# The fourth layer of a four-layer block: hand-set order of work replaced by a list for each engine

**Profile.** One profiled execution on the slowest core, in us unless ns is written; L12 is line 12 of the kernel. 1 busy time (PEld: TensorE's weight loads), 2 busy tenths in 40 slices (PEclk: granted clock), 3 DMA queues, 4 the chain that ended last, 5 costly groups with the idle time before them and its releaser, 6 DMA issues. The chain is left out here.

```text
span 943.5 us, 14626 instructions
## 1 busy us (share of the span) xinstructions
PE 893.7 (95%) x5540; PEld 761.3 (81%) x5540; DVE 626.1 (66%) x1152; ACT 493.3 (52%) x915; POOL 76.6 (8%) x87
## 2 busy tenths in 40 slices
PE   4999999999999999899999999998999899889788
PEld 3867679999988788667899999886789678679666
DVE  4788986555564578876655556446798777887563
ACT  4456855545454344774544445334656755445651
POOL 3000000000000000000000000004580000220010
PEclk9999999999999999999999999998999999989999
DMA  8764044655666575324555566656744145534101
GB/s 331 205 203 155 24 135 154 184 185 182 193 219 191 158 227 181 113 90 123 190 179 180 183 189 232 193 151 189 247 135 135 62 128 184 152 98 130 46 1 45
DMA packets 96789, 148.71 MB, mean 158 GB/s; under 512 B 6272, under 2 KB 59680, under 8 KB 96592
## 3 DMA queue, kind: packets, MB, share of 16 engines
q1 hardware_dynamic: 94512, 140.50, 47.2%
q10 hardware_dynamic: 1296, 4.87, 1.5%
q0 software_dynamic: 912, 2.41, 1.0%
HBM read 146.71 MB, written 1.05 MB: 157 GB/s over the span
## 5 line engine op out<-in xcount | busy, mean ns | idle before, releaser
L1205 DVE TENSOR_TENSOR w_lo<-w_raw,w_hi 128x1024 fp32r<-128x1024 f32 (+1 forms) x261 | 309.8, 1207 | 123.2 <-ACT w_hi L743 118.7
L743 ACT ACTIVATE w_hi<-w_raw 128x1024 fp32r<-128x1024 f32 (+1 forms) x261 | 266.4, 1040 | 139.6 <-DMA w_raw<-in_w_gate_up 53.2
L1995 PE MATMUL ps<-w_hi,hT_lo 128*128 128x512 f32 (+3 forms) x448 | 176.2, 393 | 9.9 <-DVE w_lo L1205 4.7
L1995 PE MATMUL ps<-hT_hi,w_lo 128*128 128x256 f32 x640 | 181.4, 283 | 0.0
L1996 PE MATMUL ps<-hT_hi,w_hi 128*128 128x256 f32 x640 | 181.1, 283 | 0.0
L1997 PE MATMUL ps<-hT_lo,w_hi 128*128 128x256 f32 x640 | 181.1, 283 | 0.0
L1997 PE MATMUL ps<-w_lo,hT_hi 128*128 128x512 f32 (+3 forms) x448 | 171.2, 382 | 0.0
L1996 PE MATMUL ps<-w_hi,hT_hi 128*128 128x512 f32 (+3 forms) x448 | 170.9, 381 | 0.0
L1995 PEld LDWEIGHTS ps<-hT_hi,w_lo 128*128 128x128 f32 x640 | 122.9, 192 | 0.4 <-DVE w_lo L1205 0.4
L1996 PEld LDWEIGHTS ps<-hT_hi,w_hi 128*128 128x128 f32 x640 | 122.9, 192 | 0.0
L1997 PEld LDWEIGHTS ps<-hT_lo,w_hi 128*128 128x128 f32 x640 | 122.9, 192 | 0.0
(11 more groups left out here) (234 smaller groups left out, 1208.3 us busy)
## 6 DMA issues: line engine op xcount, KB each, us to landing
w_raw<-in_w_gate_up SPq DMA_DIRECT2D x176, 256.0 KB, 4.4
w_raw<-in_w_down SPq DMA_DIRECT2D x44, 512.0 KB, 3.6
w_raw<-in_w_in_e SPq DMA_DIRECT2D x38, 512.0 KB, 4.8
w_raw<-in_w_qkv_o SPq DMA_DIRECT2D x24, 512.0 KB, 3.7
w_raw<-in_w_in_o SPq DMA_DIRECT2D x20, 512.0 KB, 3.7
w_raw<-in_w_out_e SPq DMA_DIRECT2D x16, 512.0 KB, 3.4
w_raw<-in_w_out_o SPq DMA_DIRECT2D x16, 512.0 KB, 3.6
w_raw<-in_w_in_e SPq DMA_DIRECT2D x8, 268.0 KB, 5.0
```

What stands on the lines that cost most here:

```text
L743: n.activation(w_hi[:, u % RING, 0:size], w_raw[:, u % RING, 0:size], ACT.Copy).then_inc(hi_ready, 1)
L1205: v.tensor_tensor(w_lo[:, u % RING, 0:size], w_raw[:, u % RING, 0:size], w_hi[:, u % RING, 0:size].bitcast(F32), ALU.subtract).then_inc(lo ...
L1995: m.matmul(o, lhs[1], rhs[0], start=start, stop=False)
```

**Timings so far.**

| what | value |
|---|---|
| time of the profiled execution | 945.42 us |
| its span | 943.5 us |
| TensorE (PE) busy, share of the span | 893.7 us, 95% |
| VectorE (DVE) busy | 626.1 us, 66% |
| ScalarE (ACT) busy | 493.3 us, 52% |
| GpSimd (POOL) busy | 76.6 us, 8% |
| mean granted TensorE clock | 0.986 |
| mean of one low half of a unit (line 1205) | 1207 ns |
| fourth layer, stretch 840.5 to 879.5 us: PE busy | 38.98 of 39.00 us |

**Computes.**

```python
cq, ckv, kpe, qd, kd, vd, gate = _split(rmsnorm(x, norm) @ w_in, SPLIT_O)   # 256, 128, 32, 512, 512, 512, 1024
q  = (rmsnorm(cq, g_cq) @ w_cq_b).reshape(B, S, 8, 96)
kv = (rmsnorm(ckv, g_ckv) @ w_ckv_b).reshape(B, S, 8, 128)
kc = concatenate([kv[..., :64], broadcast(kpe)], -1);  v_c = kv[..., 64:]
qc, kc = rotate_last_32(rmsnorm(q, gq_c)), rotate_last_32(rmsnorm(kc, gk_c))
oc = softmax(qc @ kc.T / sqrt(96)) @ v_c                                     # 8 heads, "MLA"
qd, kd = rotate_first_16(rmsnorm(qd, gq_d)), rotate_first_16(rmsnorm(kd, gk_d))  # 4 heads, two halves each
od = (softmax(q1 @ k1.T / 8) - lam * softmax(q2 @ k2.T / 8)) @ vd            # 4 heads of width 128
od = rmsnorm(od, g_sub_d) * (1 - lam_init)
x  = x + (concatenate([oc, od], -1) * silu(gate)) @ w_out
```

**Patch.** The step order of the fourth layer is written as four lists, PE_3, ACT_3, DVE_3 and POOL_3, and each engine walks its own. The squares of the four sets of heads go to places of their own in the buffer of transposed rows (squares_of) instead of one shared scratch; their sums have places of their own too. The power for the MLA queries and keys is split in two calls, one for each. The values' chunk (w_in_o_2b) accumulates in the other pair of banks. The factors of a pair of heads are made together. Each gate chunk is copied out by ScalarE and VectorE, half each.

```diff
-for _name, _banks in [("w_in_o_2", (0, 2, 0)), ("w_cq_b_2", (2, 0)), ("w_ckv_b_2", (2, 0)), ("w_in_o_2b", (0,)),
+for _name, _banks in [("w_in_o_2", (0, 2, 0)), ("w_cq_b_2", (2, 0)), ("w_ckv_b_2", (2, 0)), ("w_in_o_2b", (2,)),
...
+PE_3 = [("unit", 1, 0), ("unit", 1, 1), ("unit", 1, 2), ("unit", 1, 3), ("unit", 2, 0), ("F", 0), ("unit", 2, 1),
+        ("unit", 2, 2), ("unit", 2, 3), ("F", 1), ("unit", 3, 0), ("unit", 3, 1), ("prep", 0), ("prep", 1),
+        ("unit", 4, 0), ("prep", 2), ("unit", 5, 0), ("S", 0), ("unit", 5, 1), ("unit", 5, 2), ("S", 1),
+        ("unit", 5, 3), ("prep", 3), ("T", 0, 0), ("unit", 6, 0), ("unit", 6, 1), ("S", 2), ("T", 0, 1),
+        ("unit", 6, 2), ("T", 1, 0), ("unit", 6, 3), ("T", 1, 1), ("PV", 0), ("S", 3), ("prep", 4), ("unit", 7, 0),
+        ("T", 2, 0), ("PV", 1), ("prep", 8), ("prep", 5), ("unit", 7, 1), ("prep", 9), ("T", 2, 1), ("S", 4),
+        ("unit", 7, 2), ("PV", 2), ("T", 3, 0), ("T", 3, 1), ("S", 5), ("prep", 6), ("PV", 3), ("T", 4, 0),
+        ("unit", 7, 3), ("prep", 10), ("T", 4, 1), ("ODSUM",), ("prep", 7), ("prep", 11), ("S", 6), ("T", 5, 0),
+        ("PV", 4), ("OF",), ("T", 5, 1), ("S", 7), ("PV", 5), ("out", 0, 0), ("T", 6, 0), ("T", 6, 1), ("out", 0, 1),
+        ("T", 7, 0), ("T", 7, 1), ("PV", 6), ("PV", 7), ("out", 0, 2), ("out", 0, 3)]
+
+ACT_3 = [("take", 0), ("LAMX",), ("hi", 2, 0), ("hi", 2, 1), ("hi", 2, 2), ("hi", 2, 3), ("hi", 3, 0), ("hi", 3, 1),
+         ("take", 1), ("hi", 4, 0), ("SQ", "qd"), ("LH", 0), ("hi", 5, 0), ("hi", 5, 1), ("hi", 5, 2), ("take", 2),
+         ("SQ", "kd"), ("LH", 1), ("hi", 5, 3), ("take", 3), ("hi", 6, 0), ("hi", 6, 1), ("hi", 6, 2), ("D", 0),
+         ("take", 4), ("SQ", "qc"), ("D", 2), ("E", 0, 0), ("E", 0, 1), ("hi", 6, 3), ("E", 1, 0), ("take", 5),
+         ("SQ", "kc"), ("C", 0, 0), ("E", 1, 1), ("hi", 7, 0), ("C", 0, 1), ("E", 2, 0), ("E", 2, 1), ("hi", 7, 1),
+         ("hi", 7, 2), ("C", 1, 0), ("gt", 6, 0), ("hi", 7, 3), ("hi", 8, 0), ("C", 1, 1), ("hi", 8, 1), ("OD", 0),
+         ("D", 4), ("C", 2, 0), ("D", 8), ("E", 3, 0), ("E", 3, 1), ("hi", 8, 2), ("C", 2, 1), ("OD", 1),
+         ("hi", 8, 3), ("hi", 9, 0), ("E", 4, 0), ("E", 4, 1), ("C", 3, 0), ("OD", 2), ("C", 3, 1), ("D", 6),
+         ("E", 5, 0), ("OD", 3), ("E", 5, 1), ("C", 4, 0), ("gt", 7, 0), ("D", 10), ("C", 4, 1), ("SILU",),
+         ("E", 6, 0), ("E", 6, 1), ("C", 5, 0), ("C", 5, 1), ("OH", 0), ("MH", 4), ("OH", 1), ("E", 7, 0),
+         ("E", 7, 1), ("MH", 5), ("C", 6, 0), ("C", 6, 1), ("C", 7, 0), ("C", 7, 1), ("hi", 9, 1), ("MH", 6),
+         ("hi", 9, 2), ("MH", 7), ("hi", 9, 3)]
+
+DVE_3 = [("take", 0), ("LAMD",), ("GT",), ("LS",), ("lo", 2, 0), ("lo", 2, 1), ("lo", 2, 2), ("lo", 2, 3),
+         ("lo", 3, 0), ("LAMS",), ("LSC",), ("take", 1), ("lo", 3, 1), ("lo", 4, 0), ("RED", "qd"), ("LL", 0),
+         ("lo", 5, 0), ("lo", 5, 1), ("SCL", "qd"), ("take", 2), ("ROT", "qd"), ("RED", "kd"), ("lo", 5, 2),
+         ("LL", 1), ("take", 3), ("SCL", "kd"), ("ROT", "kd"), ("take", 4), ("KCAT",), ("RED", "qc"), ("lo", 5, 3),
+         ("X", 0, 0), ("X", 0, 1), ("lo", 6, 0), ("D", 1), ("SC", 0, 0), ("SC", 0, 1), ("SCL", "qc"), ("X", 1, 0),
+         ("lo", 6, 1), ("take", 5), ("lo", 6, 2), ("D", 3), ("X", 1, 1), ("lo", 6, 3), ("SC", 1, 0), ("RED", "kc"),
+         ("GN", "qc"), ("X", 2, 0), ("X", 2, 1), ("SC", 1, 1), ("SCL", "kc"), ("ROT", "qc"), ("lo", 7, 0),
+         ("gt", 6, 1), ("SC", 2, 0), ("GN", "kc"), ("ROT", "kc"), ("lo", 7, 1), ("X", 3, 0), ("X", 3, 1), ("D", 5),
+         ("SC", 2, 1), ("lo", 7, 2), ("SC", 3, 0), ("SC", 3, 1), ("X", 4, 0), ("D", 9), ("lo", 7, 3), ("X", 4, 1),
+         ("lo", 8, 0), ("SC", 4, 0), ("SC", 4, 1), ("lo", 8, 1), ("lo", 8, 2), ("X", 5, 0), ("X", 5, 1),
+         ("SC", 5, 0), ("gt", 7, 1), ("ODMS",), ("SC", 5, 1), ("D", 7), ("DG",), ("X", 6, 0), ("X", 6, 1), ("D", 11),
+         ("lo", 8, 3), ("MP", 4), ("ON", 0), ("ON", 1), ("OL", 0), ("SC", 6, 0), ("ML", 4), ("SC", 6, 1),
+         ("X", 7, 0), ("OL", 1), ("X", 7, 1), ("MP", 5), ("SC", 7, 0), ("SC", 7, 1), ("ML", 5), ("MP", 6), ("MP", 7),
+         ("ML", 6), ("ML", 7), ("lo", 9, 0), ("lo", 9, 1), ("lo", 9, 2), ("lo", 9, 3)]
+
+POOL_3 = [("POW", "lora"), ("POW", "qd"), ("POW", "kd"), ("POW", "qc"), ("POW", "kc"), ("ODP",), ("ODG",)]
...
+    lora_ss, lora_rs = small[:, 248:252], small[:, 252:256]
...
+    CHUNK_3 = {1: ("w_in_o_2", 1), 2: ("w_in_o_2", 2), 3: ("w_cq_b_2", 0), 4: ("w_ckv_b_2", 0), 5: ("w_in_o_2", 3),
+               6: ("w_in_o_2", 4), 7: ("w_in_o_2", 5), 8: ("w_out_o_2", 0), 9: ("w_out_o_2", 1)}
+    DENSE_3 = {0: (DENSE["w_in_o_2"],), 1: (DENSE["w_in_o_2"] + 1,), 2: (DENSE["w_in_o_2"] + 2,),
+               3: (DENSE["w_cq_b_2"], DENSE["w_cq_b_2"] + 1), 4: (DENSE["w_ckv_b_2"], DENSE["w_ckv_b_2"] + 1),
+               5: (DENSE["w_in_o_2b"],)}
+
+    def unit_3(c, k):
+
+        return FIRST[CHUNK_3[c]] + k
+
+    def dest_3(c):
+
+        if c in (3, 4):
+            buf, n = (lo_q, 768) if c == 3 else (lo_kv, 1024)
+            return [(d, buf, lo, w) for d, (lo, w) in zip(DENSE_3[c], cut(0, n))]
+        return [(DENSE_3[c][0], z3, *COLS["w_in_o_2"][0][3 if c == 5 else c])]
+
+    SQ_3 = {"qd": (16, 1024, HD), "kd": (20, 1024, HD), "qc": (8, 1536, MLA_D), "kc": (16, 1536, MLA_D)}
+    AT_3 = {"qd": 0, "kd": 16, "qc": 32, "kc": 48}
+
+    def squares_of(name):
+
+        b, n, w = SQ_3[name]
+        flat = reg[:, b:b + n // T, :].rearrange("p b t -> p (b t)")
+        return flat.rearrange("p (t h d) -> p t h d", t=NT, d=w)
+
+    def heads_of(name):
+
+        return {"qd": heads(z3[:, :, 416:928]), "kd": heads(z3[:, :, 928:1440]), "qc": heads(lo_q, MLA_D), "kc": kcat}[name]
...
-        power("lora", hrs[:, 0:4], hss[:, 0:4], 4)
-        power("qd", hrs[:, 4:20], hss[:, 4:20], 16)
-        power("kd", hrs[:, 20:36], hss[:, 20:36], 16)
-        power("mla", hrs[:, 0:32], hss[:, 0:32], 32)
+        for what, *at in POOL_3:
+            if what == "POW" and at[0] == "lora":
+                power("lora", lora_rs, lora_ss, 4)
+            elif what == "POW":
+                lo = AT_3[at[0]]
+                power(at[0], hrs[:, lo:lo + 16], hss[:, lo:lo + 16], 16)
+            elif what == "ODP":
...
+        def take_3(c):
+
+            act.wait_ge(units_used, LAST[CHUNK_3[c]] if c else LAST["w_in_o_2", 0])
+            for d, buf, lo, w in dest_3(c):
+                n.activation(buf[:, 0, lo:lo + w], ps[:, BANK[d], 0:w], ACT.Copy).then_inc(acc_free[0], 1)
+
+        def squares_3(name):
+
+            if name == "kc":
+                act.wait_ge(sem("kcat"), 1)
+                act.wait_ge(sem("qd_ms"), 1)
+                act.wait_ge(sem("kd_ms"), 1)
+            else:
+                d = DENSE_3[{"qd": 1, "kd": 2, "qc": 3}[name]][-1]
+                for t in range(NT):
+                    act.wait_ge(acc_free[t], d + 1)
+            n.activation(squares_of(name), heads_of(name), ACT.Square).then_inc(sem(name + "_sq"), 1)
+
+        def drain_3(k):
+
+            f = FILL["prep3", k]
+            rows = MLA_D if k >= 4 else P
             act.wait_ge(t_filled, f + 1)
...
+            n.activation(reg[0:rows, 2 * k:2 * k + 2, :].rearrange("p b t -> p (b t)"), ps[0:rows, TB + f % 2, :],
+                         ACT.Copy).then_inc(t_drained[f % 2], 1)
+
+        def heads_3():
+
+            for what, *at in ACT_3:
+                if what == "hi":
+                    split(unit_3(*at) + 1)
+                elif what == "take":
+                    take_3(at[0])
...
+                elif what == "OD":
+                    if at[0] == 0:
+                        act.wait_ge(sem("kcat"), 1)
+                        act.wait_ge(t_filled, max(FILL["prep3", k] for k in range(4)) + 1)
+                    mix_high("attn3", 2 * at[0] + 1)
...
+            if INST[stage][2 * p + h].get("lam"):
+                link(v.tensor_tensor(fac[:, k, :], fac[:, k, :], bc(lam[:, 2:3], [P, 2]), ALU.mult))
...
+        def scale_3(name):
+
+            if name in ("qd", "kd"):
+                head_scale(name, AT_3[name], 8, HD, heads_of(name), gain(f"g{name[0]}_d_2"))
+            else:
+                head_scale(name, AT_3[name], 8, MLA_D, heads_of(name))
+
+        def gain_3(name):
+
+            src = heads_of(name)
+            for t in range(NT):
+                ins = v.tensor_tensor(src[:, t], src[:, t], bc(gain(f"g{name[0]}_c_2").unsqueeze(1), [P, 8, MLA_D]),
+                                      ALU.mult)
+            link(ins)
+
+        def rotate_3(name):
+
+            lo, w, table_ = (0, 16, rope_part) if name in ("qd", "kd") else (64, 32, rope_mla)
+            src = heads_of(name)[:, :, :, lo:lo + w]
+            rotate(src, [src], table_, 8, w // 2)
+            dve.sem_inc(sem(name + "_ready"), 1)
+
...
+                elif what == "RED":
+                    head_sums(at[0], AT_3[at[0]], 8, SQ_3[at[0]][2], squares_of(at[0]))
+                elif what == "SCL":
+                    scale_3(at[0])
```

(263 more changed lines are left out.)

286 lines of the change are left out of this document (69 added, 217 removed).

**Effect.** The changed kernel takes 924.54 us (median of 4 runs, 923.49 to 926.28) against 946.72 us for the kernel before (4 runs, 945.24 to 948.93; the forecast had set out from 948.06).

What follows compares the result with a forecast made beforehand. TensorE's path was taken to bound the end: 16.8 us of gaps plus 6 of slow clock, less 5 and 2 remaining, gives about 16 us at best, taken as 12. From 948.06 us it predicted 936 us, range 929 to 944.

Steps and rivals of the forecast that it cites:

- 16.8 us in gaps: Fourth layer: four stretches in which TensorE runs nothing, 3.5, 4.4, 6.5 and 2.3 us, to be covered by the new order.
- The 5 us that it left as idle: Fourth layer, 142 us: some 5 us of TensorE idle time expected to remain after the change, at the third layer's rate.
- the rate of the third layer: Third layer, already worked from lists: two stretches leave TensorE 0.1 and 2.7 us idle in 40 us each.
- about 6 us of slow clock: Fourth layer: estimated loss at half clock after gaps, about 3 us after 840 us plus shorter pieces near 820 and 885 us.
- 16 us as the best case: Fourth layer, TensorE: 16.8 us of gaps plus 6 of slow clock, less 5 idle and 2 slow clock remaining.
- The cut from 16 to 12 us: Fourth layer: gain lowered from about 16 to 12 us because head statistics and last pairs stay chains of several engines.
- What it took off for the changed kernel, 2 us: Fourth layer, 142 us: 2 us of slow TensorE clock expected to remain, at the third layer's rate.
- The rival of the forecast: Fourth layer, VectorE: values' halves ahead of head statistics delay first scores by 5 us, 953 us; chance of slower 0.06.

**Why the forecast was right on the cause and wrong on the size.**

**What happened.** The kernel went from 946.72 to 924.54 us, a ratio of 0.9763 (0.9739 to 0.9788), because the new order of work covers TensorE's waits in the fourth layer: its idle time there fell from 17.2 to 5.7 us, and with the gaps went 6.3 us of slow clock. With the old order written into the new lists, everything else of the change kept, the kernel took 950.2 us. The larger part lies behind the first scores: with the new order up to the scores of the fourth pair and the MLA transposes in a block behind the gate units, as before, it took 943.8 us. Of the 19 us that this is above the changed kernel, some 5 are waits longer than the kernel before had, and about 14 are left for the order behind the first scores.

**The mechanism was forecast, and holds.** The forecast said that TensorE sets the end, that it loses 16.8 us in gaps, and that units of the values and of the gate between the transposes and scores would cover most of them. The trace shows it: in the layer, idle time fell by 11.5 us, and the forecast had 11.8. The 5 us that it left as idle, by the rate of the third layer, were right in size, with some luck: the rate rests on little more than one gap of 2.2 us in 80 us of the third layer, and here the 5 us are mostly two waits, of 2.76 and 1.71 us.

**The step that failed is the size of the sum.** The forecast added 16.8 us of gaps and about 6 us of slow clock, took off 5 and 2 us as what would remain, got 16 us as the best case and settled on 12; 22.2 us were measured. Two things went wrong.

- The cut from 16 to 12 us had no row behind it. It was made for chains of several engines that were thought to stay, the head statistics and the last pairs. The first did stay, as the wait of 2.76 us, but it is among the 5 us that were already taken off. The second did not: the changed kernel's stretch of 18.4 us around the last pairs has 0.15 us of idle time, where that of the kernel before had 2.3 us in 18.9.
- The clock was mis-sized. The forecast counted three slow stretches of the kernel before, near 820, 840 and 885 us, at about 6 us; by length times missing clock they are 6.4 us. It left out a fourth, from 897.8 to 901.1 us, which is 1.7 us. What it took off for the changed kernel, 2 us, would be 2.8 at the rate of its own rows of the third layer; 1.7 us were left. Outside the gaps the change won 6.3 us there, not 4.

Gaps and clock together, 11.5 and 6.3 us, account for 17.8 of the layer's 20.4 us. The other 2.6 us of busy time, and the 1.8 us by which the medians differ more than the layer does in the profiled executions, stay unexplained.

**Idle time brings the slow clock, as far as it was tested.** With the two longest gaps of the kernel before filled with products of no use, the stretches behind them ran at 1.00 in place of 0.50 and 0.57. The time fell by only 1.7 us (ratio 0.9975); in the traced execution the clock then stayed down longer behind later gaps, at 0.53 for 11 us. The Trainium skill says of this, in "TensorE: Matmul & The Clock Gate", under "What's actually happening", that "the default state is throttled, and activity releases the throttle"; the traces agree: 0.50 behind a gap of 3.25 us, 1.00 when the same gap was filled. So a gap costs its own length and can cost a slow stretch after it. Not every gap does: the third layer is the same code in all seven profiled kernels and has the same gap of 2.2 us near 740 us in each, but its stretch from 720 to 760 us ran at 0.96 in four of them, the kernel before among them, and at 1.00 in three, the changed kernel among them. What decides it no run shows, so the 6.3 us hold for the two executions that were traced. The mean clock of the changed kernel's four executions was 0.993 to 0.994, and that of the kernel before 0.982 to 0.990 over 29.

**The private places, the split power and the other accumulators win nothing alone, but the order needs them.** With one scratch for all squares and one power for the MLA queries and keys, in the new order, the kernel took 930.6 us. With the values accumulating where the scores go, and the scores therefore behind all the values' units, it took 929.9 us. Put back, each costs 5 to 6 us of the 22; kept with the old order they bring nothing (950.2 us).

**The rival of the forecast did not occur.** It held that the values' halves on VectorE would delay the first scores by 5 us, to 953 us in all. The first scores started 51.0 us after the layer's first product, against 65.2 us before. Three units of the values, 36 products of 0.227 us or 8.2 us, and one block of transposes moved behind them. Of the other 6 us, gaps that closed are 4.4: up to the first scores TensorE stood idle for 8.2 us before and for 3.8 after.

**Why the MLA transposes gain by coming early.** With them in a block behind the gate units, ScalarE has the Silu (1.91 us) and the load of its table (1.28 us) ahead of the first copy, and TensorE waits for that copy: 2.76 us in the kernel before, and 3.76 us in the kernel that has the new order only up to the fourth pair's scores. In the new order all of ScalarE's copies of these transposes stand ahead of the Silu, while gate units and the first attention's products keep TensorE busy.

**What to carry to other kernels.**

Where TensorE sets the end, price a gap as its length and the slow stretch that can follow: here 11.5 us of closed gaps came with 6.3 us of clock in a gain of 20.4 us. Add the clock up over every stretch below full speed, and cut a sum only for a wait that a row shows and that is not taken off already. When an order is to cover waits, look first for buffers, accumulators and shared reductions that forbid it. Freeing them won nothing alone, but putting them back cost this order 5 to 6 us each.

**What the runs showed of the hardware.**

At the longest gap left behind the first scores, 1.71 us ahead of the factors of the subtracted norm, VectorE is slower beside GpSimd. The eight diagonal products of the norm's factors and the product of GpSimd with the gates start together in the changed kernel. The changed kernel's chain of waits has for the eight:

```profile
885.95 2.19 DVE table L1980 x2
888.14 0.32 issue
888.46 1.25 DVE table L1980 x6
```

and its GpSimd timeline:

```profile
886.05 2.40 POOL L805 TENSOR_TENSOR z<-z 128x1024 f32<-128x1024 f32 x1
```

Two of them took 2.19 us while GpSimd ran (until 888.45 us), the other six 1.25 us. In the kernel before, GpSimd's product had ended at 899.71 us, before they began, and all eight took 1.65 us, by its VectorE timeline:

```profile
900.08 1.65 DVE L1920 TENSOR_SCALAR table<-table,small 128x128 f32<-128x128 f32 x8
```

Two more kernels show the same: 3.73 us with all of GpSimd's product beside them (the new order up to the fourth pair's scores), 2.67 us with half of it (the old order in the new lists). Not all of VectorE's work is slowed: two maxima over scores in the accumulators took 1.29 us beside GpSimd's product in the second of these, and 1.28 us in the changed kernel without it. No run of the new order took the overlap away, so its price in time, at most the gap of 1.71 us, was not measured. "GPSIMD Engine Reference" of the Trainium skill, under "1. Specifications", states that GpSimd's interfaces to the on-chip memory are shared with VectorE, with contention for VectorE instructions in a two-port mode or with two inputs from that memory. The rows agree as far as they go; in which mode the eight products run no run shows.

GpSimd's power on 128 partitions took 2.90 to 3.94 us for 16 columns and 5.43 to 6.47 us for 32. The two halves took 3.94 and 3.67 us in the changed kernel, so the split costs GpSimd 1 to 2 us and gives the first half early.
